# A hybrid decoder trunk: one mixer's last third moved one to two steps later against the feed-forward tiles of another block

## Chip, cores and metric

One Trainium2 chip, 8 NeuronCores, one sequence of the batch per core, the same program on each, no traffic between cores. The metric is device microseconds of the slowest core.

## What is computed

`x` is [8, 2048, 1024]. Four layers, each of a mixer and a feed-forward part, both with a residual, and a last norm:

```
h = rmsnorm(x); q,k,v,g,gk,u,rx,rg = split(h @ w_in)
y_gla = rmsnorm_head(gated_linear_attention(q,k,v,gk)) * silu(g)   # 4 heads, chunks of 64
y_s5  = rmsnorm(glu(s5(u)));   y_rg = rmsnorm(rg_lru(conv4(rx)) * gelu(rg))
x = x + concat(y_gla, y_s5, y_rg) @ w_out
h = rmsnorm(x); up, gv = split(h @ w_up)
x = x + (gelu(conv3(up)) * gv) @ w_down                              # D_FF 2816
```

## The kernel before

**Blocks and slots.** A core has 16 blocks: 4 layers times 4 pieces of 512 tokens, features on the 128 partitions. The mixer of block n = t + 1 is computed in the same slot t as the feed-forward part of block t. Slot -1 has the mixer of block 0 alone (the prologue), slot 15 the feed-forward part alone. A slot has NQ = 30 steps s on every engine, and each engine's program is written out in that order, step by step; semaphores (`Steps`) name what each one has done.

**Feed-forward.** Steps 0 to 21 are up steps: PE multiplies 8 tiles for the up half (`u`, PSUM bank s % 2) and 8 for the gate half (`g`, bank 2 + s % 2), 128x512 each; ScalarE (ACT) takes the up half out (`affine`, L864, and the copy `cyb`, L869), VectorE (DVE) adds two taps of the convolution (`up_conv`), ACT applies gelu, and DVE multiplies with the gate half (`gated`, step ('tt', j)) into `interm`. Step s writes banks that step s - 2 has used, so the up half waits for ('s0', s - 2) and the gate half for ('tt', s - 2). Steps 22 to 29 are down tiles i = 0 to 7: 22 matmuls over j each, into bank i % 2, which DVE adds to the residual in `XB` ('add', i), and ACT and DVE square and sum for the next layer's norm (`n1_square`, `n1_sum`). Weights of step s come in a ring of 4 buffers; the POOL queue loads step s + 4 when PE has done step s (`ring_load`).

**Mixer.** After the up step or down tile of step s, PE runs `mix(n, s)`; the same function of the other engines does its share in the same step. Here it matters from step 15 on. The attention runs in two pairs of heads p. `pv_inter(n, p, ..)` gives a pair's output in banks 4, 5 or 6, 7; ACT squares it ('so', p), PE sums the squares with ones ('ss', p), ACT's `visit` turns the sum into a factor ('gln', 'gex': Ln and Exp, between two loads of the activation table, since gelu is in another set), DVE's `gla_out` scales and gates into `Am`. DVE's ('n', i) are the norms of the two other groups. `oproj(n, i)`, i = 0 to 7, is the output projection, two of them a step, into banks 4, 5; DVE adds them to `XB` ('ad', i), ACT squares ('n2s', i), DVE sums (z1, z2, z3), PE sums over partitions (`n2_ones`), ACT gives the factor ('n2ln', 'n2ex') and DVE's `norm2` writes the 8 tiles of `Af`, for which up step 0 of the next slot waits. In step 22 PE calls `mix` in the middle of down tile 0, ahead of j = 20, where it starts to wait for ('tt', 20) and ('tt', 21).

DVE's order within a step is `mix`, `up_conv(s)`, `gated(s - 1)`, but for steps called late, whose `mix` comes last. ACT's is `mix`, `affine(s)`, `gelu(s - 1)`, `visit`, `n1_square`.

**Other queues.** POOL also loads the mixer's weight tiles (`tile_load` into `mring`): o6, o7 and those of the next block (rx, rg, u) when `oproj` has freed their place. The SP queue loads `Am` for the next block after `oproj` 7, stores the residual (`xs`) in four pieces in steps 24, 26, 28 and 29, and passes the tile `u` through memory (us, then 8 loads) for the state-space part, which PE uses in step 5 (`s5_in`).

**Set-up slots.** In slots t = 2, 6 and 10 (n % 4 == 3) the next layer's state-space matrices are made in steps 22 to 29: DVE groups b, xr, xi, er, ei, a (`SET_DVE`, `SET_DVE_2`), PE and ACT work (wh, kt, sin, cos). POOL clears two buffers in step 21, behind ('fm', 1, 1), the last of `gla_out`.

Of the kernel before, what the change touches and what calls it, by code (L numbers as in the profile page):

```python
# [14 lines left out]
NB = 16  # L15
NJ = 22
# [51 lines left out]
def build_program():  # L68
# [243 lines left out]
    def tensor_program(e):  # L312
# [108 lines left out]
        def mix(n, s):  # L421
# [78 lines left out]
            elif s == 12:  # L500
                act(n, 'tl1')
                scores(n, 0, 0)
            elif s == 13:
                act(n, 'sqs')
                dve(n, 'g3')
                for nm, b, q in (('nr', M0, 0), ('ns', M1, 2)):
                    for i in range(2):
                        ins = mm(B(b), onesb[:], SQ[:, q + i, :], i == 0, i == 1)
                    mx_pe.did(ins, n, nm)
                dve(n, ('P', 0, 3))  # L510
                scores(n, 0, 1)
            elif s == 14:
                dve(n, ('P', 0, 7))
                scores(n, 1, 0)
            elif s == 15:
                act(n, 'ln')
                e.wait_ge(mx_pool.h, mx_pool.at(n, ('R', 0, 7)))
                pv_inter(n, 0, 0)
                pv_inter(n, 0, 1)
                dve(n, ('P', 1, 3))  # L520
                scores(n, 1, 1)
            elif s in (16, 18):
                p = (s - 16) // 2
                act(n, ('so', p))
                dve(n, ('f', 0, 1) if p else ('P', 1, 7))
                for hl in range(2):
                    ins = mm(B((M0 if p else M2) + hl), onesb[:], SQ[:, 4 + hl, :], True, True)
                mx_pe.did(ins, n, ('ss', p))
            elif s == 17:
                e.wait_ge(mx_pool.h, mx_pool.at(n, ('R', 1, 7)))  # L530
                act(n, ('gln', 0))
                pv_inter(n, 1, 0)
                pv_inter(n, 1, 1)
            elif s == 22:
                dve(n, ('fm', 1, 1))
                dve(n, ('n', 3))
                oproj(n, 0)
                oproj(n, 1)
            elif 23 <= s <= 26:
                i = s - 23  # L540
                if i < 3:
                    dve(n, ('ad', i))
                    oproj(n, 2 * i + 2)
                    oproj(n, 2 * i + 3)
                else:
                    n2_ones(n)
# [35 lines left out]
        for t in slots:  # L582
            n, b = t + 1, t % 4
            for s in range(NQ):
# [19 lines left out]
                elif t >= 0:  # L604
# [8 lines left out]
                    for j in UPS:  # L613
                        if i == 0 and j == 20 and n < NB:
                            mix(n, s)
# [4 lines left out]
                if n < NB:  # L620
                    if t >= 0 and s == 0:
                        n1_ones(t - 1)
                    if t < 0 or s != NJ:
                        mix(n, s)
# [11 lines left out]
    def scalar_program(e):  # L636
# [38 lines left out]
        def mix(n, s):  # L675
# [53 lines left out]
            elif s in (16, 18):  # L729
                p = (s - 16) // 2  # L730
                pe(n, ('o', p, 1))
                mx_act.did(act(SQ[:, 4:6, :], ps[:, M0 + 2 * p:M0 + 2 * p + 2, :], AF.Square), n, ('so', p))
            elif 23 <= s <= 26:
                i = s - 23
# [5 lines left out]
            elif s == 27:  # L740
# [7 lines left out]
        def visit(n, s):  # L748
# [41 lines left out]
            elif s in (16, 18):  # L790
                p = (s - 16) // 2
# [133 lines left out]
    def vector_program(e):  # L925
# [240 lines left out]
        def mix(n, s):  # L1166
# [81 lines left out]
            elif s in (17, 20):  # L1248
                gla_out(n, (s - 17) // 3)
# [5 lines left out]
            elif 23 <= s <= 26:  # L1255
                i = s - 23
# [13 lines left out]
            elif s == 27:  # L1270
                own(n, ('ad', 3))
                norm2(n, 0, 4)
            elif s == 28:
                norm2(n, 4, 8)
# [65 lines left out]
        for t in slots:  # L1340
            n = t + 1
            for s in range(NQ):
                if t >= 0 and s == 0:
                    n1_sum(t - 1, 6)
                late = t >= 0 and 17 <= s <= 20
# [35 lines left out]
    def pool_program(e):  # L1381
# [38 lines left out]
        def mix(n, s):  # L1420
# [27 lines left out]
            elif s == 23:  # L1448
                tile_load(n, 'o6', (n, ('op', 0)))
                tile_load(n, 'o7', (n, ('op', 1)))  # L1450
            elif s in (24, 25, 26) and n + 1 < NB:
                for i, w in enumerate({24: ('rx0', 'rx1'), 25: ('rg0', 'rg1'), 26: ('u0', 'u1')}[s]):
                    tile_load(n + 1, w, (n, ('op', 2 * (s - 23) + i)))
# [31 lines left out]
    def sync_program(e):  # L1485
# [10 lines left out]
        def mix(n, s):  # L1496
# [16 lines left out]
            elif s == 26 and n + 1 < NB:  # L1513
# [119 lines left out]
```

## Time and profile before

| | |
|---|---|
| time, median of 3 runs | 3110.87 us (3108.62 to 3112.07) |
| profiled execution, its own time | 3110.43 us |
| its span, slowest core (core 5) | 3108.8 us; the cores 3096.6 to 3108.8 |
| busy, share of the span | PE 93%, DVE 69%, ACT 53%, POOL 22% |
| DMA | 507.69 MB, mean 163 GB/s |
| granted TensorE clock, mean | 0.980 on core 5 |

A row of a timeline has the start, the time during which it is busy, the engine, the line, the operation, out<-in, the shape and the count; in brackets the idle time of the engine before it and what ended it. Most rows of PE have line 314, that of the helper `mm`, so the tile names tell them apart: `Af,ring` is an up step, `interm,ring` a down tile, `Am,mring` a projection, `SQ,onesb` a sum over partitions, `PT,vtok` and `qT,Rb` the pair's output.

### The profile page before, as it was taken

What the parts mean: (1) busy time and instruction counts of PE and PEld (TensorE: products, weight loads), DVE (VectorE), ACT (ScalarE), POOL (GpSimd) and SP (SyncE); (2) the same over time, 40 slices, a digit from 0 to 9 for tenths busy, and PEclk for the clock granted to TensorE, in tenths of its full rate; (3) what the DMA queues carried; (4) which work ended last, traced back from release to release, by engine and by line L of the source; (5) the groups of instructions that cost most, each with busy time, mean ns of one, the idle gap of its engine ahead of it and who ended that gap; (6) DMA issues with size and microseconds to landing.
All of it is one profiled execution on the core that took longest, in us unless ns stands there. A gap on an engine that the chain in (4) does not pass through costs nothing.

```text
span 3108.8 us, 52410 instructions; the slowest of 8 cores (3096.6 to 3108.8 us)
## 1 busy us (share of the span) xinstructions
PE 2880.8 (93%) x17098; PEld 1301.4 (42%) x17098; DVE 2140.7 (69%) x3648; ACT 1645.0 (53%) x2441; POOL 670.5 (22%) x1196
## 2 busy tenths in 40 slices
PE   4479999999999999999999999999999999998998
PEld 1234444444444444444444444444444444443443
DVE  7667585688757667488775758668885766756664
ACT  6657364555636546364664636456463654735442
POOL 2212122131211212123121211213221121311210
PEclk9789999999999999999999999999999999999999
DMA  7679998989999899998989899898998989998887
GB/s 149 136 133 160 180 180 159 169 155 180 163 158 165 157 190 162 173 173 153 178 159 190 166 172 161 163 182 156 183 178 157 167 157 172 159 157 144 152 150 134
DMA packets 189045, 507.69 MB, mean 163 GB/s; under 512 B 52208, under 2 KB 58352, under 8 KB 182512
## 3 DMA queue, kind: packets, MB, share of 16 engines
q0 software_dynamic: 133488, 393.87, 78.5%
q1 hardware_dynamic: 55296, 110.49, 11.0%
q8 instruction: 146, 2.39, 0.3%
q14 instruction: 115, 0.94, 0.1%
HBM read 838.32 MB, written 53.48 MB: 287 GB/s over the span
## 4 chain that ended last, share of the span: by engine, by line
PE 64%; DVE 11%; DMA 10%; issue 6%; ACT 6%; SPq 2%; DVEq 0%; ACTq 0%; POOLq 0%
PE ps L314 64%; DMA ring<-w_up 5%; DMA u<-us 2%; ACT L650 2%; DVE fcv L935 2%; DMA us<-uT 2%; ACT fcv L638 2%; SPq L1487 1%; DVE interm L927 1%; ACT L653 1%; DVE sun_t L927 1%; DVE Pst L935 1%; DMA mring<-w_in 1%; ACT rstd L638 1%; DVE Af L935 1%
## 5 line engine op out<-in xcount | busy, mean ns | idle before, releaser
L314 PE MATMUL ps<-Af,ring 128*128 128x512 bf16 x5632 | 1298.3, 383 | 79.3 <-DVE interm L927 44.9
L314 PEld LDWEIGHTS ps<-Af,ring 128*128 128x128 bf16 x5632 | 533.6, 98 | 768.9 <-issue 179.8
L935 DVE SCALAR_TENSOR_TENSOR fcv<-ps,pp,fcv 128x511 f32<-128x511 f32 x704 | 523.9, 744 | 242.9 <-ACT cyb L869 240.9
L314 PE MATMUL ps<-Am,mring 128*128 128x512 bf16 x2816 | 648.5, 382 | 29.4 <-DVE Am L927 16.4
L314 PE MATMUL ps<-interm,ring 128*128 128x512 bf16 x2816 | 623.9, 379 | 1.9 <-DMA ring<-w_down 1.9
L638 ACT ACTIVATE fcv<-ps,pp 128x512 f32<-128x512 f32 x352 | 274.7, 780 | 493.9 <-PE ps L314 488.0
L1383 POOL DMA_DIRECT2D ring<-w_up x352 | 190.3, 541 | 1249.4 <-PE ps L314 1199.6
L927 DVE TENSOR_TENSOR XB<-XB,ps 128x512 f32<-128x512 f32 (+1 forms) x192 | 165.1, 865 | 395.3 <-PE ps L314 389.4
L314 PEld LDWEIGHTS ps<-Am,mring 128*128 128x128 bf16 x2816 | 274.4, 98 | 371.7 <-issue 50.7
L314 PEld LDWEIGHTS ps<-interm,ring 128*128 128x128 bf16 x2816 | 274.9, 98 | 331.7 <-issue 2.8
L638 ACT ACTIVATE fcv<-fcv 128x512 f32<-128x512 f32 x355 | 228.7, 644 | 40.7 <-DVE fcv L935 40.4
L927 DVE TENSOR_TENSOR interm<-fcv,ps 128x512 bf16<-128x512 f32 x352 | 238.5, 678 | 4.8 <-ACT fcv L638 4.8
L1383 POOL DMA_DIRECT2D mring<-w_in x288 | 152.3, 535 | 339.0 <-PE ps L314 327.5
L1383 POOL DMA_DIRECT2D ring<-w_down x128 | 67.7, 529 | 538.3 <-PE ps L314 538.3
L650 ACT ACT_TABLE_LOAD x141 | 180.9, 1283 | 2.6
L653 ACT ACT_TABLE_LOAD x133 | 170.6, 1283 | 4.3 <-PEq L69 1.1
L1418 POOL TENSOR_SCALAR Rb<-Pst,gsc 128x128 bf16<-128x128 f32 x224 | 133.1, 608 | 108.8 <-DVE Pst L935 107.4
L638 ACT ACTIVATE xc<-XB 128x1024 f32<-128x1024 f32 x32 | 33.8, 1057 | 212.9 <-DVE tw L927 118.9
L638 ACT ACTIVATE fcv<-XB 128x512 f32<-128x512 f32 x119 | 73.9, 621 | 119.7 <-DVE fcv L927 107.1
L314 PE MATMUL ps<-mring,Am 128*128 128x512 bf16 x512 | 121.4, 386 | 13.7 <-ACT vtok L657 8.7
L1383 POOL DMA_DIRECT2D mring<-w_out x128 | 67.8, 531 | 155.2 <-PE ps L314 135.6
L935 DVE SCALAR_TENSOR_TENSOR Af<-XB,pp,rstd 128x512 bf16<-128x512 f32 x128 | 87.5, 746 | 14.9 <-ACT rstd L638 13.9
(215 smaller groups left out, 2687.6 us busy)
## 6 DMA issues: line engine op xcount, KB each, us to landing
ring<-w_up POOLq DMA_DIRECT2D x352, 512.0 KB, 8.3
ring<-w_down POOLq DMA_DIRECT2D x128, 704.0 KB, 8.9
mring<-w_in POOLq DMA_DIRECT2D x288, 256.0 KB, 9.7
mring<-w_out POOLq DMA_DIRECT2D x128, 256.0 KB, 8.4
xs<-XB SPq DMA_DIRECT2D x48, 512.0 KB, 10.0
XB<-xs SPq DMA_DIRECT2D x12, 2048.0 KB, 12.2
Am<-hm SPq DMA_DIRECT2D x15, 1024.0 KB, 12.9
hm<-interm SPq DMA_DIRECT2D x13, 1024.0 KB, 12.1
```

Source lines behind the costliest of these rows:

```text
L314: return e.matmul(out, lhsT=lhsT, rhs=rhs, start=start, stop=stop, skip_group_check=True, **kw)
L638: return e.activation(out=out, in_=in_, func=func, **kw)
L650: e.preload_act_table(AF.Gelu_apprx_tanh)
L653: e.preload_act_table_set("natural_log_exp_and_others")
L927: return e.tensor_tensor(out=out, in0=in0, in1=in1, op=op)
L935: return e.scalar_tensor_tensor(out=out, in0=in0, scalar=scalar, in1=in1, op0=op0, op1=op1)
L1383: e.dma_start(out=out, in_=in_).then_inc(sig.h, 16)
L1418: mx_pool.did(e.tensor_scalar(out=Rb[p][:, c, :], in0=src, scalar1=gsc[:, p, c:c + 1], scalar2=None, op0=ALU.mult), n, ('R', p, c))
L1487: e.dma_start(out=out, in_=in_).then_inc(sig.h, 16)
```

## The change

The second pair's output, its squares, sum, visit and `gla_out` move by one or two steps (PE: output 17 to 18, sum 18 to 19; ACT: squares 18 to 19, visit 18 to 20; DVE: `gla_out` 20 to 22). `oproj` and all that follows it up to `norm2` move by one step on every engine, with the loads of POOL and SP that wait for it. Down tile 0 is no longer cut at j = 20: `mix` of step 22 comes after it, and has nothing left on PE. Step 20 is no longer among DVE's late steps.

```diff
@@ -519,25 +519,25 @@
                 scores(n, 1, 1)
-            elif s in (16, 18):
-                p = (s - 16) // 2
+            elif s in (16, 19):
+                p = (s - 16) // 3
                 act(n, ('so', p))
...
                 mx_pe.did(ins, n, ('ss', p))
-            elif s == 17:
+            elif s == 18:
                 e.wait_ge(mx_pool.h, mx_pool.at(n, ('R', 1, 7)))
...
                 pv_inter(n, 1, 1)
-            elif s == 22:
+            elif s == 23:
                 dve(n, ('fm', 1, 1))
...
                 oproj(n, 1)
-            elif 23 <= s <= 26:
-                i = s - 23
+            elif 24 <= s <= 27:
+                i = s - 24
                 if i < 3:
@@ -611,8 +611,6 @@
                     for j in UPS:
-                        if i == 0 and j == 20 and n < NB:
-                            mix(n, s)
                         if i == 0 and j >= 20:
@@ -620,8 +618,7 @@
                         n1_ones(t - 1)
-                    if t < 0 or s != NJ:
-                        mix(n, s)
+                    mix(n, s)
                     at = SET_PE_0 if t < 0 else SET_PE
@@ -726,18 +723,18 @@
                 mx_act.did(act(SQ[:, 2:4, :], yS[:], AF.Square, scale=0.5), n, 'sqs')
-            elif s in (16, 18):
-                p = (s - 16) // 2
+            elif s in (16, 19):
+                p = (s - 16) // 3
                 pe(n, ('o', p, 1))
                 mx_act.did(act(SQ[:, 4:6, :], ps[:, M0 + 2 * p:M0 + 2 * p + 2, :], AF.Square), n, ('so', p))
-            elif 23 <= s <= 26:
-                i = s - 23
+            elif 24 <= s <= 27:
+                i = s - 24
                 dve(n, ('ad', i))
...
                 mx_act.did(act(dst, XB[n % 2][:, 2 * i:2 * i + 2, :], AF.Square), n, ('n2s', i))
-            elif s == 27:
+            elif s == 28:
                 exp_set()
@@ -787,8 +784,8 @@
                 gelu_set()
-            elif s in (16, 18):
-                p = (s - 16) // 2
+            elif s in (16, 20):
+                p = (s - 16) // 4
                 exp_set()
@@ -1245,15 +1242,15 @@
                 chain(n, 1, 1)
-            elif s in (17, 20):
-                gla_out(n, (s - 17) // 3)
+            elif s in (17, 22):
+                gla_out(n, (s - 17) // 5)
             elif s in (18, 19):
...
                     mx_dve.did(stt_(Am[:, row + i, :], src[:, i, :], pcol(l, c0 + i), rstd[:, s - 18, :], ALU.mult, ALU.mult), n, ('n', 2 * (s - 18) + i))
-            elif 23 <= s <= 26:
-                i = s - 23
+            elif 24 <= s <= 27:
+                i = s - 24
                 pe(n, ('op', 2 * i + 1))
@@ -1267,10 +1264,10 @@
                     mx_dve.did(tt_(SQ[:, 0, :], xc[:, 0, :], xc[:, 1, :], ALU.add), n, 'z3')
-            elif s == 27:
+            elif s == 28:
                 own(n, ('ad', 3))
                 norm2(n, 0, 4)
-            elif s == 28:
+            elif s == 29:
                 norm2(n, 4, 8)
@@ -1342,7 +1339,7 @@
                     n1_sum(t - 1, 6)
-                late = t >= 0 and 17 <= s <= 20
+                late = t >= 0 and 17 <= s <= 19
                 if s == NJ and t >= 0:
@@ -1445,12 +1442,12 @@
                 tile_load(n, 'o5', (n, 'g3'))
-            elif s == 23:
+            elif s == 24:
                 tile_load(n, 'o6', (n, ('op', 0)))
                 tile_load(n, 'o7', (n, ('op', 1)))
-            elif s in (24, 25, 26) and n + 1 < NB:
-                for i, w in enumerate({24: ('rx0', 'rx1'), 25: ('rg0', 'rg1'), 26: ('u0', 'u1')}[s]):
-                    tile_load(n + 1, w, (n, ('op', 2 * (s - 23) + i)))
+            elif s in (25, 26, 27) and n + 1 < NB:
+                for i, w in enumerate({25: ('rx0', 'rx1'), 26: ('rg0', 'rg1'), 27: ('u0', 'u1')}[s]):
+                    tile_load(n + 1, w, (n, ('op', 2 * (s - 24) + i)))
 
@@ -1510,7 +1507,7 @@
                 move(x_l, XB[n % 2][:], x_d[n] if n < 4 else xs_d[n % 4])
-            elif s == 26 and n + 1 < NB:
+            elif s == 27 and n + 1 < NB:
                 e.wait_ge(mx_pe.h, mx_pe.at(n, ('op', 7)))
```

## Rows read from the trace of the kernel before

**Rows 1.** the page's first line.
```profile
span 3108.8 us, 52410 instructions; the slowest of 8 cores (3096.6 to 3108.8 us)
```

**Rows 2.** who PE waited for, core 5, 190 to 2480 us (us, times, longest).
```profile
PE ps L314 <- DVE interm L927: 33.1, 50, 1.6
PE ps L314 <- DMA ring<-w_up: 23.3, 9, 4.0
PE ps L314 <- DMA u<-us: 9.1, 4, 3.5
```

**Rows 3.** the same of core 0.
```profile
PE ps L314 <- DMA u<-us: 18.7, 11, 3.0
...
PE ps L314 <- DMA ring<-w_up: 5.2, 4, 1.7
```

**Rows 4.** timeline of PE, slot 4 (start us, us long, what).
```profile
1045.49 0.27 PE L314 MATMUL ps<-PT,vtok 128*128 128x128 bf16 x2
...
1047.01 3.63 PE L314 MATMUL ps<-Af,ring 128*128 128x512 bf16 x16
...
1058.60 5.39 PE L314 MATMUL ps<-Af,ring 128*128 128x512 bf16 x24 [1.55 <-DVE interm L927]
...
1063.82 4.48 PE L314 MATMUL ps<-interm,ring 128*128 128x512 bf16 x20
...
1068.14 3.62 PE L314 MATMUL ps<-Am,mring 128*128 128x512 bf16 x16
```

**Rows 5.** timeline of ACT, same stretch.
```profile
1050.38 1.28 ACT L653 ACT_TABLE_LOAD   x1
...
1051.67 1.11 ACT L638 ACTIVATE grs<-ps,epst 128x1024 f32<-128x1024 f32 x1
...
1055.25 0.78 ACT L638 ACTIVATE fcv<-ps,pp 128x512 f32<-128x512 f32 x1
```

**Rows 6.** timeline of DVE, same stretch.
```profile
1047.91 0.68 DVE L927 TENSOR_TENSOR interm<-fcv,ps 128x512 bf16<-128x512 f32 x1
...
1057.77 0.68 DVE L927 TENSOR_TENSOR interm<-fcv,ps 128x512 bf16<-128x512 f32 x1
...
1061.87 1.40 DVE L935 SCALAR_TENSOR_TENSOR tw<-ps,pp,grs 128x512 f32<-128x512 f32 x2
...
1066.95 0.69 DVE L927 TENSOR_TENSOR interm<-fcv,ps 128x512 bf16<-128x512 f32 x1 [0.30 <-ACT fcv L638]
```

**Rows 7.** timeline of DVE, end of the same slot.
```profile
1108.25 2.73 DVE L935 SCALAR_TENSOR_TENSOR Af<-XB,pp,rstd 128x512 bf16<-128x512 f32 x4
```

**Rows 8.** instructions of tile Am, 1062 to 1130 us: its load.
```profile
DMA to landing us min/median/max: 14.4/14.4/14.4
```

**Rows 9.** DMA share, 1062 to 1130 us in 40 slices, in tenths.
```profile
DMA  4899940798999999999999999999999999999999
```

**Rows 10.** timeline of PE, behind a long wait (slot 10's start).
```profile
2041.07 5.30 PE L314 MATMUL ps<-Af,ring 128*128 128x512 bf16 x16 [3.50 <-DMA ring<-w_up]
```

**Rows 11.** busy time, set-up slot 2: PE, PEld, DVE, ACT, POOL; clock, DMA.
```profile
684.00:743.00 59.00, 56.41 (x308) 27.16 (x307) 50.12 (x66) 24.86 (x28) 16.24 (x22) 1.00 0.98 176
```

**Rows 12.** timeline of the same stretch: DVE, ACT and PE.
```profile
722.71 0.69 DVE L927 TENSOR_TENSOR SQ<-xc 128x512 bf16<-128x512 f32 x1
...
732.80 0.64 ACT L638 ACTIVATE Ts<-angf 128x520 f32<-128x520 f32 x1
...
743.08 3.62 PE L314 MATMUL ps<-Af,ring 128*128 128x512 bf16 x16
```

**Rows 13.** timeline of the prologue: ACT, DVE and PE.
```profile
130.98 1.28 ACT L650 ACT_TABLE_LOAD   x1
...
139.93 1.28 ACT L653 ACT_TABLE_LOAD   x1
...
142.74 5.39 DVE L935 SCALAR_TENSOR_TENSOR Af<-XB,pp,fcv 128x512 bf16<-128x512 f32 x8 [7.61 <-ACT fcv L638]
...
152.33 6.08 PE L314 MATMUL ps<-Am,mring 128*128 128x512 bf16 x16 [16.43 <-DVE Am L927]
```


## The prediction, made before the changed kernel was run

> **What bounds the kernel now.** I read the page first: TensorE (PE) is busy nearly all of the 3108.8 us span [rows 1], so a microsecond counts only where PE stands still or waits its turn behind something. The second view is who PE waited for in slots 0 to 11 (a slot is one pass over t). Two causes carry it: the gated tile `interm` of VectorE (DVE), 33.1 us in 50 waits, and DMAs, w_up 23.3 and u 9.1 us on core 5 [rows 2]. On core 0 the same two DMAs cost 5.2 and 18.7 us [rows 3]: where one is short the other is long. Two tiles as far apart as the first up tile and `u` trade waits like this when both hang on one train of transfers; the reader is to see one late train, not two late tiles.
>
> The third view is the timeline of one ordinary slot. Its PE rows [rows 4] give the rates: 20 matmuls of down 0 take 1068.14 - 1063.82 = 4.32 us, 0.216 each, so an up step is 3.46, a down tile 4.75, a pair of `oproj` 3.46. The second `pv_inter` pair is 1047.01 - 1045.49 = 1.52. The longest wait of the up steps is the 1.55 us before 1058.60, in the gate half of step 20. ScalarE (ACT) and DVE rows of the same stretch [rows 5, 6] say why: the norm visit starts with a table load at 1050.38 and frees ACT only for the `affine` at 1055.25; 3.2 us after that DVE has finished the gated tile of the step before (1057.77 + 0.68), and PE goes on 0.15 later. The visit, not VectorE's load, sets these waits.
>
> **The change, part by part.** No instruction is added or removed; everything is order.
>
> Head of the tail (steps 17 to 23), by hand from [rows 4 to 6]. Gate half of step 18 needs tile 16, which DVE has at 1047.91 + 0.68 = 1048.6. Today the pair before step 18 covers that; moved behind it, PE waits until 1048.74, where today the same half begins anyway, and step 18 still ends at 1050.47. The pair now follows: to 1051.99. Step 19 then runs to 1055.44 without a wait (tile 17 is there at 1053.3), the norm sums (0.43) to 1055.87, step 20 to 1059.33 (tile 18 at 1057.2: ACT is free, the old 1.55 is gone), the gate half of step 21 to 1062.9. That is 0.9 earlier than 1063.82. But the visit now starts behind `gelu` 19, near 1059.2, takes the same 4.9 us and frees ACT at 1064.1, and `affine` 21 follows it. Tile 20 is ready 3.2 us later, at 1067.3; tile 21, by the distance of today's last two steps (1066.95 + 0.69 follows the conv by 1.6), at 1068.25. Down 0, now in one piece, reaches j = 20 at 1067.2: it waits 0.2 and 0.8 and ends at 1068.6. Today `oproj` 0 and 1 (3.46) stand there and cover it [rows 4]. Down 1 and `oproj` 0, 1 end at 1076.85; today the second `oproj` pair starts at 1068.14 + 3.46 + 0.43 + 4.75 = 1076.78. So the waits of 33.1 us are not saved, they move into down 0: +0.1 per slot, 15 slots, **+1.5 us**. Bounds: -2.8 per slot (33.1 / 12) if ACT does not bind, +1 if the last two tiles come 0.9 later. Cover of `gla_out`: its 2.6 us (1061.87 to 1064.47) now run under down 1, and `oproj` 0 needs them only at 1073.3, DVE has them near 1070.9.
>
> The Trainium skill ("ScalarE: Activation LUTs", What ACT_TABLE_LOAD costs) puts every switch of the table at 2.66 us, 1.38 of it a drain. The row has 1.28, with the next activation at 1051.67, right behind the load of 1050.38 [rows 5]; by the page's figure the two loads of the visit would hold `affine` 21 another 2.8 us, all of it in front of down 0's last tiles, 15 x 2.8 = 41 us; by the row it is 0.
>
> End of the slot, normal slots. All `oproj` pairs, the squares, sums and `norm2` come one step later, so from the end of the last `oproj` pair to the next slot's up 0 PE has 3 down tiles and the 3-matmul sum (14.9 us) instead of 4 (19.65). The chain from that same end to the last `Af` tile is 14.35 us in the trace (it ends at 1108.25 + 2.73 = 1110.98 [rows 7], with the pair ending at 1096.63), since its second half queues behind one addition and one sum that wait for the down tile; shifted by one tile it has the same shape. Margin: 14.9 - 14.35 - 0.15 = 0.4 us, today 5.1. I take 0; beyond it every 0.1 us costs 0.1 in each of 12 slots. The load of `Am` (SP queue) and of u0, u1 (POOL queue) start 4.75 later as well; `Am` takes 14.4 us to land [rows 8] and is first used 14.9 + 3.46 = 18.4 us after the pair, so 4 us remain; u0 comes 0.5 us after that use.
>
> The train of transfers. POOL loads ring tile s+4 only when PE has left step s. Down 0 now ends at 1068.6, not at 1071.9 behind `oproj` 0, 1: the loads of down 4 and on are issued 3.25 us earlier. The row of DMA shares shows that the engines have nothing to do just then (the digits 4, 0 and 7 between 1070.5 and 1075.6, 1.7 us each) and are full from there to the end of the window [rows 9], so an earlier start is an earlier end. Up 0's load is issued 3.4 us earlier too and no longer behind u0 and u1, which are 512 KB; its first use stays at 52.4 us after down 0. The `u` tile, served by the same train, gains the same. Worth: 3.25 us in each of the 9 ordinary slots among 0 to 11, where a wait of 1.5 us or more stands today in most, **-29 us**. Bounds: 0 if the engines' rate and not the start sets the landing, and 41 if all goes: 23.3 + 9.1 on core 5 plus what PE loses behind the long waits, where 16 matmuls take 5.30 instead of 3.61 us [rows 10, 12], five times 1.7. I take the shift of the start because the idle slice is in the row. The SP queue's second `xs` store now comes ahead of the `Am` load; both are off the sum.
>
> The Trainium skill ("DMA: Bandwidth & Descriptors", Issuing engines are not separate DMA queues) says that transfers of all issuing engines share the same 16 DMA engines and interleave. That agrees with two causes that trade waits [rows 2, 3]; by it the store moved forward takes engines from up 0's load. See the second rival.
>
> Set-up slots (t = 2, 6, 10). Here DVE is busy 50.12 of 59 us [rows 11] and PE already follows it. The set-up work keeps its steps while additions and norms move behind one group more of it. By hand: `gla_out` (2.5) goes ahead of the whole queue, tile 21 is 0.6 later; the sum `z3` (722.71 today [rows 12]) now stands behind the last set-up group too, and ends at 734.0; PE waits 3.7 us at `oproj` 2 and 2.1 at `n2_ones`. Then the sine with its two table loads (732.80 [rows 12]), which today follows the norm, comes ahead of it on ACT and holds `Ln` to 738.4; the KT copy behind costs PE 2.4 at kt1. `Af` is done at 747.5, up 0 starts at 748.45 against 743.08: +5.4 each, **+16.2 us**. Bounds: +3.1 (only `gla_out` and tile 21) and +7. POOL's two clears (5.3 us) now wait for the later `fm`, up to 696.3; down 3's load behind them is needed at 709, no cost.
>
> Prologue (t = -1), no down tiles, all latency. ACT runs the second visit before `pn_rstd(2)`: the first visit's last load starts at 130.98 and `pn_rstd(2)`'s at 139.93. Moved to steps 19 and 20, the visit falls behind it, so DVE's 8 `Af` tiles (142.74 [rows 13]) start near 135.1 and no longer stand in front of `gla_out`: **-7.7 us** at 152.33. The visit then runs under those tiles. Bounds 0 and -8.
>
> **Sum.** +1.5 - 29.3 + 16.2 - 7.7 = -19.3. The profiled execution took 3110.4 us around a span of 3108.8, and the median of the runs shown is 3110.9, so they are the same: 3110.4 - 19.3 = 3091.
>
> **The rivals.** (a) The waits at steps 17 to 21 really go, because `affine` 21 is not held. For: 33.1 us of waits [rows 2]. Against: 4.9 us of visit in front of it [rows 5]. 3091 - 1.5 - 41.4 (2.76 x 15) = 3048. (b) Slower: the landing of up 0 and `u` is set by the engines' rate, the earlier start is eaten by what now interleaves. For: shares of 9 over 50 us [rows 9]. Against: the idle slice. Then the relief is 0 and the time 3091 + 29 = 3120. The other terms add up to +10, so it decides the sign from where less than 10 us of the relief stays, 1.1 of the 3.25 per slot. (c) The margin of 0.4 at `Af` does not hold: one addition and sum more (1.3 us) in the chain costs 0.95 in 12 slots, 3102. (d) The change nets nothing: relief and set-up cancel, 3105 to 3116. (e) The table switch of 2.66 us, 3091 + 41 = 3132.
>
> **How the numbers follow.** My sum 0.62 (its own range 3077 to 3103), (a) 0.07, (b) 0.13, (c) 0.09, (d) 0.08, (e) 0.01. What a measurement of this kernel can tell from no change is 0.2%, 6.2 us: faster than 3104.7 is my sum, (a) and 0.07 of (c), 0.76; same is (d), 0.02 of (b) and 0.02 of (c), 0.12; slower is the rest of (b) and (e), 0.12. The range 3074 to 3112 leaves out (a) and most of (b) and (e).
>
> **What would show it.** Right: in an ordinary slot the waits for `interm` move from steps 19, 20 to down 0's j = 20, 21, about 1 us, and steps 15 to 17 keep theirs, the total near 30 us; w_up and u together fall from 32 us to under 10 on core 5; in set-up slots PE waits for XB (about 3.7) and SQ (2.1); `oproj` 0 of the prologue starts near 144.6. Wrong: w_up still above 15 us; waits for `Af` in every slot; u0's w_in late at the slot's start.

## The result, and the profile after

The changed kernel took 3130.14 us (median of four runs on one chip, beside 3111.47 us of the kernel before): ratio **1.0064 [1.0036, 1.0091]**, slower by 0.6%. One of the four (3464.95 us) had the cores of one die at a lower granted clock; it counts in no ratio here, and the median of the other three is 3126.44 us. Forecast were 3091.0 us and faster. The profiled execution took 3123.41 us.

```profile
span 3121.8 us, 52410 instructions; the slowest of 8 cores (3116.1 to 3121.8 us)
```

To see where the time went I cut each core's trace at the first weight load of down 0 in every slot, and took the median over the eight cores; slot t is the stretch from its down 0 to the next slot's. Differences to the kernel before, in us:

| part | forecast | after |
|---|---|---|
| prologue (to down 0 of slot 0) | -7.7 | -7.4 |
| ordinary slots, nine of 0 to 11 | -28.4 | -14.8 |
| set-up slots 2, 6, 10 | +16.5 | +32.4 (+11.7, +9.0, +11.7) |
| slots 12, 13 | +0.2 | +4.0 |
| slots 14, 15 | +0.1 | +1.0 |
| sum | -19.3 | +15.2 |

(Lines of the code are three lower than before: L924 is what L927 was; in e12 below they are one higher than before. The forecast of a line is the text's terms, with its +0.1 per slot spread over the slots.)

**An ordinary slot.** PE, slot 4 of the changed kernel, core 1; these rows answer to [rows 4] (start, us, what; in brackets idle before, and who ended it).

```profile
1045.65 1.89 PE L314 MATMUL ps<-Af,ring 128*128 128x512 bf16 x8 [1.35 <-DVE interm L924]
...
1052.79 7.22 PE L314 MATMUL ps<-Af,ring 128*128 128x512 bf16 x32
1059.85 4.90 PE L314 MATMUL ps<-interm,ring 128*128 128x512 bf16 x21
1065.36 5.25 PE L314 MATMUL ps<-interm,ring 128*128 128x512 bf16 x23 [0.61 <-DVE interm L924]
...
1103.90 9.66 PE L314 MATMUL ps<-interm,ring 128*128 128x512 bf16 x44
1113.40 3.62 PE L314 MATMUL ps<-Af,ring 128*128 128x512 bf16 x16
```

The 1.55 us in step 20 is gone and 0.61 us has come in down 0, after its 21 first matmuls, that is ahead of j = 21. ScalarE's visit is the reason, as in [rows 5]; VectorE's last two gated tiles follow it, and its last `Af` group ends 0.54 us ahead of up 0 (1110.13 + 2.73 against 1113.40), where 0.4 were worked out from [rows 7]:

```profile
1059.73 1.28 ACT L647 ACT_TABLE_LOAD   x1
1061.03 0.78 ACT L635 ACTIVATE fcv<-ps,pp 128x512 f32<-128x512 f32 x1
```
```profile
1064.53 0.69 DVE L924 TENSOR_TENSOR interm<-fcv,ps 128x512 bf16<-128x512 f32 x1 [0.30 <-ACT fcv L635]
...
1110.13 2.73 DVE L932 SCALAR_TENSOR_TENSOR Af<-XB,pp,rstd 128x512 bf16<-128x512 f32 x4
```

**Whom PE waited for**, core 5, 180 to 2500 us (us, times, longest), beside [rows 2]:

```profile
PE ps L314 <- DVE interm L924: 30.9, 49, 1.7
PE ps L314 <- DVE XB L924: 19.5, 6, 5.3
PE ps L314 <- DMA u<-us: 15.8, 10, 2.3
PE ps L314 <- DMA mring<-w_in: 7.3, 6, 1.7
PE ps L314 <- ACT KT L842: 5.9, 3, 2.1
```

The wait for w_up, 23.3 us before, is gone. But `u` has gone from 9.1 to 15.8 and w_in has come up. On core 0, where [rows 3] had 5.2 and 18.7, the changed kernel has u 17.8 and w_in 6.8: of its 24 us of DMA waits nothing has gone. The third line that was not there is XB, 19.5 us in six waits, two in each set-up slot.

**The hop of u.** SP's queue, core 5. Before, block 10, where up 0 had waited 3.3 us for w_up; then after, block 9, where it had not waited. Store, eight loads, first user:

```profile
1872.50 0.37 SPq L1487 DMA_DIRECT2D us<-uT  x1
1879.61 4.37 SPq L1487 DMA_DIRECT2D u<-us  x8
...
1896.57 1.10 PE L314 MATMUL ps<-u,WH 128*128 128x64 bf16 x32
```
```profile
1684.16 0.37 SPq L1484 DMA_DIRECT2D us<-uT  x1
1694.06 11.94 SPq L1484 DMA_DIRECT2D u<-us  x8
...
1711.16 1.09 PE L314 MATMUL ps<-u,WH 128*128 128x64 bf16 x32 [1.53 <-DMA u<-us]
```

The store takes 9.9 us instead of 7.1 until the loads go, and issuing the eight loads 11.9 instead of 4.4. From the store's issue to the last landing it is 20.7 and 26.8 us; PE comes 24.1 us behind the issue when nothing holds it (1896.57 - 1872.50). So the hop is a second, separate deadline. These two blocks are far apart in the spread. Over all cores and blocks 1 to 12 of the kernel before, the median hop is 22.9 us where PE had waited more than 2 us for w_up and 24.2 where it had not (19.2 to 27.3); in the changed kernel it is 26.0. So the missing wait at up 0 explains only a part of the longer hop.

**A third deadline.** `mring<-w_in` names the weights of the mixer's projections. Nearly all of its new waits stand at one place, `vproj` in step 4 (rows `mring,Am`): 7.4 us a core against 0.4 before, in 180 to 2500 us. POOL issues the load of v0 when PE has done projection u0, at the start of the slot, so this tile too hangs on PE. No experiment moved that load or its use; that the wait is of the same kind as u's is argued from the order of the program. One of these waits, core 5:

```profile
1700.18 3.61 PE L314 MATMUL ps<-mring,Am 128*128 128x512 bf16 x16 [1.08 <-DMA mring<-w_in]
```

What PE waited for in the nine ordinary slots, and how long it was busy, in each profiled execution (sum over the slots, mean of the eight cores, us; the experiments are told below):

| kernel | w_up | u | w_in | all idle time | busy |
|---|---|---|---|---|---|
| before | 16.8 | 7.3 | 0.9 | 61.8 | 1594.6 |
| changed kernel | 0.3 | 11.5 | 7.6 | 51.8 | 1591.4 |
| e1 | 0.9 | 9.2 | 13.8 | 58.9 | 1595.1 |
| e3 | 0.9 | 12.3 | 11.2 | 57.1 | 1593.7 |
| e10 | 0.8 | 9.2 | 10.9 | 53.6 | 1594.2 |
| e7 | 0.1 | 8.3 | 13.1 | 53.3 | 1594.3 |
| e8 | 3.9 | 12.3 | 3.7 | 55.2 | 1588.6 |
| e11 | 3.8 | 12.9 | 2.9 | 54.6 | 1588.9 |
| e5 | 0.0 | 0.0 | 8.5 | 41.0 | 1589.6 |
| e6 | 15.5 | 0.0 | 1.5 | 53.2 | 1592.5 |
| e12 | 2.8 | 0.4 | 2.7 | 39.6 | 1585.5 |
| e13 | 0.1 | 0.0 | 6.3 | 39.2 | 1589.6 |

In the changed kernel 16.5 us of w_up waits have gone, and 4.2 us at u and 6.7 us at w_in have come.

**A set-up slot.** Slot 6 of the changed kernel, core 1: PE, then VectorE and GpSimd, then ScalarE.

```profile
1432.46 3.62 PE L314 MATMUL ps<-Am,mring 128*128 128x512 bf16 x16
1437.28 4.91 PE L314 MATMUL ps<-interm,ring 128*128 128x512 bf16 x22 [1.20 <-DVE XB L924]
1447.50 5.96 PE L314 MATMUL ps<-Am,mring 128*128 128x512 bf16 x16 [5.31 <-DVE XB L924]
...
1485.08 1.05 PE L314 MATMUL ps<-E,sun_Bw 128*128 128x128 bf16 x16 [2.09 <-ACT KT L842]
1485.97 6.60 PE L314 MATMUL ps<-interm,ring 128*128 128x512 bf16 x22
1492.41 3.62 PE L314 MATMUL ps<-Af,ring 128*128 128x512 bf16 x16
```
```profile
1430.45 0.29 DVE L924 TENSOR_TENSOR sun_Bb<-sun_Bb,sun_w 128x128 f32<-128x128 f32 x1
...
1432.10 4.17 DVE L1026 CAST sun_Bw<-sun_Bb 64x128 bf16<-64x128 f32 x4 [0.17 <-DVE sun_Bb L924]
```
```profile
1429.87 1.81 POOL L1408 MEMSET sun_Bw<- 128x2048 bf16 x1 [10.38 <-DVE Am L924]
1431.62 3.51 POOL L1409 MEMSET sun_X<- 128x4096 bf16 x1
```
```profile
1476.15 1.28 ACT L848 ACT_TABLE_LOAD   x1
1477.45 0.64 ACT L635 ACTIVATE Ts<-angf 128x520 f32<-128x520 f32 x1
1478.10 1.28 ACT L647 ACT_TABLE_LOAD   x1
1479.39 1.28 ACT L650 ACT_TABLE_LOAD   x1
1480.69 0.69 ACT L635 ACTIVATE rstd<-ps,epst 128x512 f32<-128x512 f32 x1
```

Three things are to be read. Four casts take 4.17 us beside GpSimd's clear, nearly all of it the first one: it lasts 3.10 us and ends at 1435.20, 0.07 us behind the clear's end at 1435.13. The row has the shortest, the median and the longest in ns:

```profile
L1026 DVE CAST sun_Bw<-sun_Bb x4: 224/270/3100, 1432.1 to 1436.0; 64x128 bf16<-64x128 f32 x4
```

Before (slot 2, core 5) they started behind the clear's end:

```profile
686.51 3.51 POOL L1412 MEMSET sun_X<- 128x4096 bf16 x1
...
690.16 1.19 DVE L1029 CAST sun_Bw<-sun_Bb 64x128 bf16<-64x128 f32 x4 [0.17 <-POOL sun_X L1412]
```

Behind the 5.31 us wait 16 matmuls take 5.96 us instead of 3.62: the granted clock, column PEclk, is 0.60 of full speed in that stretch, so part of it ran at the lower level (1.2 GHz) and the rest at 2.4. And behind 2.09 us of KT the 22 matmuls of a down tile take 6.60 instead of 4.91. The windows (us, then busy PE, PEld, DVE, ACT, POOL; PEclk, DMA share, GB/s):

```profile
1447.50:1453.50 6.00, 6.00 (x17) 2.27 (x18) 5.40 (x5) 1.41 (x2) 0.53 (x1) 0.60 1.02 223
1485.00:1493.00 8.00, 7.92 (x41) 3.75 (x42) 4.89 (x9) 4.78 (x5) 0.00 (x0) 0.79 0.83 138
```

From down 0 to up 0 this slot takes 70.5 us; before it takes 59.1, and 64.6 were worked out. Over the three set-up slots (mean of the eight cores) PE's idle time rises from 21.3 to 41.1 us, 6.6 a slot, and its busy time from 540.7 to 552.2 us, 3.8 a slot; the mean granted clock there falls from 0.999 to 0.977, which by itself makes 540.7 us into 552.9.

**The prologue.** On core 5, the core of [rows 13], `oproj` 0 starts at 144.52 instead of 152.33, where 144.6 were forecast. The medians of the eight cores are 145.6 and 152.4.

```profile
144.52 5.38 PE L314 MATMUL ps<-Am,mring 128*128 128x512 bf16 x16 [6.09 <-DVE Am L924]
```

### The profile page after: what moved, and what is told of

Same layout as the page of the kernel before. It is cut to its first block, busy times and chain, and to the rows that moved or that the text cites. A ratio compares the mean times of both kernels' runs of the same rounds, so it can differ in the third digit from the quotient of the medians.

```text
span 3121.8 us, 52410 instructions; the slowest of 8 cores (3116.1 to 3121.8 us)
## 1 busy us (share of the span) xinstructions
PE 2890.1 (93%) x17098; PEld 1304.4 (42%) x17098; DVE 2152.1 (69%) x3648; ACT 1644.9 (53%) x2441; POOL 669.5 (21%) x1196
## 3 DMA queue, kind: packets, MB, share of 16 engines
q1 hardware_dynamic: 55296, 110.49, 11.5%
## 4 chain that ended last, share of the span: by engine, by line
PE 60%; DVE 12%; ACT 10%; DMA 8%; issue 7%; SPq 3%; DVEq 0%; ACTq 0%; POOLq 0%
PE ps L314 60%; DMA u<-us 3%; DMA us<-uT 3%; SPq L1484 3%; ACT L647 3%; DVE fcv L932 3%; ACT fcv L635 2%; ACT L650 2%; DVE interm L924 2%; DMA mring<-w_in 1%; ACT rstd L635 1%; DMA ring<-w_up 1%; DVE Pst L932 1%; DVE sun_t L924 1%; DVE Am L932 1%
## 5 line engine op out<-in xcount | busy, mean ns | idle before, releaser
L314 PE MATMUL ps<-interm,ring 128*128 128x512 bf16 x2816 | 632.4, 380 | 13.3 <-DVE interm L924 9.1
L924 DVE TENSOR_TENSOR XB<-XB,ps 128x1024 f32<-128x1024 f32 (+1 forms) x192 | 166.2, 865 | 353.0 <-PE ps L314 347.1
L924 DVE TENSOR_TENSOR interm<-fcv,ps 128x512 bf16<-128x512 f32 x352 | 238.6, 678 | 4.8 <-ACT fcv L635 4.8
L635 ACT ACTIVATE fcv<-fcv 128x512 f32<-128x512 f32 x355 | 228.8, 645 | 23.4 <-DVE fcv L932 22.9
L932 DVE SCALAR_TENSOR_TENSOR Af<-XB,pp,rstd 128x512 bf16<-128x512 f32 x128 | 87.6, 747 | 27.3 <-ACT rstd L635 27.3
## 6 DMA issues: line engine op xcount, KB each, us to landing
XB<-xs SPq DMA_DIRECT2D x12, 2048.0 KB, 12.3
```

Of the source, the lines that this page charges most:

```text
L314: return e.matmul(out, lhsT=lhsT, rhs=rhs, start=start, stop=stop, skip_group_check=True, **kw)
L635: return e.activation(out=out, in_=in_, func=func, **kw)
L924: return e.tensor_tensor(out=out, in0=in0, in1=in1, op=op)
L932: return e.scalar_tensor_tensor(out=out, in0=in0, scalar=scalar, in1=in1, op0=op0, op1=op1)
```

## The experiments

Every line of this table is one profiled execution cut as above (differences to the kernel before, in us), and the timed ratio to the kernel before on the same chip. The intervals are 0.5 to 0.8% wide, so a part of less than some 8 us is read from the slots and not from the ratio.

| kernel | prologue | ordinary | set-up | 12, 13 | 14, 15 | ratio |
|---|---|---|---|---|---|---|
| changed kernel | -7.4 | -14.8 | +32.4 | +4.0 | +1.0 | 1.0064 [1.0036, 1.0091] |
| e1 not in set-up blocks | -8.4 | -5.1 | +5.5 | +5.1 | -0.5 | 1.0002 [0.9971, 1.0033] |
| e2 in set-up blocks only | -0.3 | +1.0 | +32.5 | +1.0 | +0.9 | 1.0070 [1.0043, 1.0096] |
| e3 late casts | -9.6 | -7.7 | +24.9 | +4.5 | +1.3 | 1.0081 [1.0053, 1.0110] |
| e10 late casts and sine | -8.2 | -9.2 | +21.7 | +4.0 | +0.4 | 1.0028 [0.9994, 1.0061] |
| e8 down 0 in one piece only | -0.1 | -14.9 | +5.6 | +3.1 | -0.6 | 1.0013 [0.9973, 1.0053] |
| e5 changed, static u | -9.0 | -28.9 | +28.3 | -14.5 | +0.8 | 0.9958 [0.9927, 0.9989] |
| e6 before, static u | -1.5 | -8.7 | -1.7 | -16.1 | -0.9 | 0.9917 [0.9893, 0.9940] |
| e7 changed, u1 early | -5.1 | -10.3 | +32.2 | -8.7 | +1.2 | 1.0029 [0.9996, 1.0063] |
| e9 mixed | -7.0 | -13.2 | +3.9 | -6.3 | -0.9 | 0.9970 [0.9937, 1.0004] |
| e11 one piece, prologue moved | -8.4 | -14.4 | +8.4 | +3.6 | +1.3 | 0.9951 [0.9926, 0.9976] |
| e12 as e11, s5_in later | -9.0 | -34.6 | +1.5 | -5.7 | -0.1 | **0.9844 [0.9818, 0.9869]** |
| e13 changed, s5_in later | -8.7 | -31.0 | +27.9 | -5.3 | +0.9 | 0.9974 [0.9946, 1.0002] |

**Which blocks (e1, e2).** The change with a condition on the block: `d = int(n % 4 != 3)` in e1, `d = int(n in (3, 7, 11))` in e2, every moved step written as `s + d` (down 0 cut where d is 0). Block 15 keeps the old order in both.

```diff
-            elif s in (16, 18):
+            elif s in (16, 18 + d):
...
-            elif s == 22:
+            elif s == 22 + d:
```

> The change in the prologue and in every slot but the three set-up slots; in those the order of before. Theory S (the set-up slots alone carry the loss, the rest is a gain): slot by slot against before, prologue -7.4, slots 0 to 11 without set-up -15, slots 12 and 13 +4, last two +1: about -17, so 3094 us, ratio 0.994. Rival T (the later tail makes the transfers slower everywhere, and the loss has to show wherever the order is changed): 3110 or more, ratio 1.000 or above.

> The change in the three set-up slots alone, the order of before elsewhere. Theory S: +32 us, 3143, ratio 1.010, with about +10.8 in each of these slots and 0 elsewhere. Rival: my terms were right (+5.4 each) and the rest of the loss comes from how the slots act on each other: +16, 3127, ratio 1.005.

e2 gave the set-up term by itself, +32.5 us and hardly anything elsewhere. So the cost arises in these three slots and needs no change in the others. Its ratio, 1.0070, lies between the two that were expected (1.010 and 1.005); the slots decide. The parts do not add up exactly: in e1 the set-up slots keep the old order and are still 5.5 us longer, where 0 was expected. e1 gave 1.0002, near the rival: without the set-up blocks the change is worth nothing that can be measured, so the relief had to be tested too. Its ordinary slots gave -5.1 us where -15 was expected, and the table of waits shows where the rest is: 13.8 us at w_in, the most of all versions.

**Inside the set-up slot (e3, e10).** Both are the changed kernel. e3 puts the casts of `sun_Bw` behind the first `sun_t` group; e10 has that and the sine of the table behind the norm on ScalarE:

```diff
-    SET_DVE_2 = {22: ('xr0',), 23: ('xi0',), ...
+    SET_DVE_2 = {22: ('xr0', 'casts'), 23: ('xi0',), ...
-    SET_ACT = {... 27: ('sin',), 28: ('kt0', 'cos'), 29: ('kt1',)}
+    SET_ACT = {... 28: ('kt0', 'sin', 'cos'), 29: ('kt1',)}
```

> The changed kernel, in which the four casts into the cleared buffer come after the first two products of the next set-up group, so behind the end of the second clear. Theory M (VectorE's casts and GpSimd's clear slow each other when they run together: 4.17 us instead of 1.19): the four casts take 1.2 us again, each set-up slot is 3 us shorter, 9 us in all against the changed kernel, about 3120 of 3130. Rival (the casts are held by the wait for their own buffer, and moving them only moves the wait): set-up slots no shorter, 3130.

> The changed kernel with two things of its set-up slots taken apart: the four casts of sun_Bw behind the first sun_t group, so that they no longer run beside GpSimd's clear of sun_X, and the sine of the table (with its two table loads) on ACT in step 28 behind the norm and the copy kt0, not in step 27 ahead of the norm. Theory M (the set-up term of 32.4 us is what I had worked out, plus 3 us of slow casts and the lower clock behind the long wait): casts 1.3 us instead of 4.2, the longest PE wait for XB 3.8 us instead of 5.3, the wait for KT 0 instead of 2.1; set-up slots +4 to +7 each against the kernel before instead of +10.8, the time 12 to 20 us under the changed kernel's. Rival: the slots end by VectorE's queue alone (Af), and the sine moved makes no difference; then only the casts' 3 us show, -9.

The time from down 0 to up 0 in slots 2, 6 and 10, median of the cores: before 59.2, 59.2, 59.1; changed 68.5, 70.0, 70.2; e3 65.9, 66.7, 67.4; e10 65.0, 64.7, 65.6. The casts take 1.32 us again, and with both disturbances out the slot comes down to 64.7 to 65.6, near the 64.6 of the forecast. That nearness is in part luck: the forecast had the sine ahead of the norm and no slower clock, e10 has the sine behind it and 5.30 us instead of 3.62 for the 16 matmuls behind the XB wait. PE and VectorE of e10, slot 6, core 5:

```profile
1418.28 4.70 PE L314 MATMUL ps<-interm,ring 128*128 128x512 bf16 x21
...
1440.75 5.30 PE L314 MATMUL ps<-Am,mring 128*128 128x512 bf16 x16 [3.86 <-DVE XB L924]
...
1482.77 3.61 PE L314 MATMUL ps<-Af,ring 128*128 128x512 bf16 x16 [1.55 <-ACT KT L842]
```
```profile
1431.56 1.32 DVE L1027 CAST sun_Bw<-sun_Bb 64x128 bf16<-64x128 f32 x4 [0.24 <-DVE sun_t L924]
```

The wait at `oproj` 2 is 3.86 us, forecast 3.7. The KT wait did not vanish; it stands in front of up 0 with 1.55 us. e10's set-up slots are +8.1, +6.7 and +6.9 us, at or above the +4 to +7 expected, and its ratio, 1.0028, is lower than the changed kernel's with intervals that overlap. e3 reached its slots but not its time: 1.0081 against the changed kernel's 1.0064, intervals that overlap. Its profiled execution (3125.93 us) was the fastest of its runs. Its ordinary slots came out 7 us worse than the changed kernel's in that execution; 3.6 us of it are longer w_in waits, and what makes these differ between executions with the same order stays open.

**Which part carries the relief (e8).** The kernel before, and only the two places that cut down 0 taken out:

```diff
-                        if i == 0 and j == 20 and n < NB:
-                            mix(n, s)
...
-                    if t < 0 or s != NJ:
-                        mix(n, s)
+                    mix(n, s)
```

> The kernel before with one part of the change: down tile 0 in one piece, the first projection pair behind it. Theory D (the early end of down tile 0 starts the train of transfers 3.45 us earlier, and about half of it comes back as a later tile u): no wait for tiles 20 and 21 (ready 0.5 us before they are needed), waits for w_up gone, waits for u on every core, 1.6 us a slot: -19 in 12 slots, 3092, ratio 0.994. Rival (the relief came from the loads of the next block being later, not from the start): 0, 3111, waits for w_up as before.

The ordinary slots show -14.9 us, the changed kernel's -14.8. Its time, 1.0013 with an interval of 0.8%, decides nothing; e11, the same kernel with the prologue moved too, settles it below. So the earlier end of down 0 gives all that the change gives in ordinary slots. Moving the pair, the visit and the projection, with the loads that follow them, gives nothing there. It trades waits: with the old order (e8, e11) 3.8 us at w_up and 2.9 to 3.7 at w_in are left, with the moved steps (changed kernel, e1, e3, e10) at most 0.9 at w_up but 7.6 to 13.8 at w_in. u was waited for on every core, as expected, but the w_up waits had not gone entirely.

**The u tile taken off PE's path (e5, e6).** PE multiplies a constant tile in `s5_in` and waits for u only in step 9, in the changed kernel (e5) and in the kernel before (e6). The state-space output is not computed from u then.

```diff
-            e.wait_ge(u4_l.h, u4_l.after(8 * (n + 1)))
+            us4 = segb[:].rearrange("p (a h c) -> p a h c", a=8, h=2)
...
-    mm(..., WH[:, pr, h, ri, :], u4[:, pr, h, :], h == 0, h == 1)
+    mm(..., WH[:, pr, h, ri, :], us4[:, pr, h, :], h == 0, h == 1)
```

> The changed kernel, but in s5_in PE multiplies the constant tile segb instead of the tile u that has come back from memory; the transfers of u stay as they are and PE waits for them only in step 9 (the state-space result is therefore not the reference's). Theory U (the relief of up 0's wait was real, 3.3 us in each ordinary slot, and was given back at the u tile, whose hop through memory takes 26 us from the store's issue to the last landing when up 0 has not waited, and 20 us when it has): the u waits, 13.6 to 17.8 us on cores 0, 1 and 5 in 180 to 2500 us, go and nothing takes their place; the sum of the ordinary slots 0 to 11 against the kernel before goes from -14.8 to about -30, the time is 14 to 18 us under the changed kernel's, ratio to the kernel before near 1.001. Rival V (one train feeds every tile; a wait removed here comes back at the next loaded tile): w_in and w_up waits grow by what the u waits lose, ordinary slots stay at -15, ratio stays at 1.006.

> The same edit on the kernel before: PE reads a constant tile in s5_in and waits for u only in step 9. Theory U: where up 0 has waited 3.5 us the hop is over in 20 us and u has not been waited for; so without the u wait every slot is in the state in which up 0 is late: the w_up waits take the place of the u waits (w_up + u on core 0 23.9 us, on core 5 32.4 us before) and rise to 28 to 36 us on each core, the time changes by less than 6 us (ratio 0.998 to 1.002). Rival V: the w_up waits stay as they are and the u waits go, -9 on core 5 and -19 on core 0, ratio 0.995. The difference of this run and the run of the changed kernel with the same edit is what the earlier end of down 0 is worth without u: by theory U about -30 in ordinary slots, by V about -15.

e5: the ordinary slots go to -28.9 us, where the forecast had -28.4. w_up stays at nothing and w_in at 5 to 14 us a core (after: 6 to 12). Rival V, that the wait would come back at the next tile, is out for this wait. The ratio, 0.9958, is lower than the 1.001 expected, because slots 12 and 13 gave 18.5 us more as well. e6 missed the first expectation: the w_up waits did not rise. They lie otherwise on the cores (4.1 us on core 5, 28.5 on core 2, where they had been 23.3 and 14.8), but their mean in ordinary slots is 15.5 us against 16.8, and the u waits went, as rival V has it. The time fell by 0.8%, more than V's 0.5%: 16.1 us of it are in slots 12 and 13, where the hop takes 30 to 35 us in the kernel before. So u is a cost of its own in both kernels, and does not simply trade with w_up. Without u in either kernel the change is worth -20 us in ordinary slots (-28.9 and -8.7), not the -28.4 of the forecast; 8.7 us are what taking the u wait away gives without the change.

**The hop started earlier (e7), and its use moved later (e13).** Both from the changed kernel. e7 moves ScalarE's copy of u1 one step earlier as well.

```diff
             (e7, PE, step 0)
                 proj(n, 'u0', M1)
-            elif s == 1:
                 act(n, 'gkl')
                 proj(n, 'u1', M0)
+            elif s == 1:
```
```diff
             (e13, PE, steps 5 and 6; VectorE)
-                act(n, ('ti', 0))
-                s5_in(n)
             elif s == 6:
+                act(n, ('ti', 0))
+                s5_in(n)
...
-                late = t >= 0 and 17 <= s <= 19
+                late = t >= 0 and (s == 6 or 17 <= s <= 19)
```

> The changed kernel with the projection u1 in step 0 instead of step 1 on PE (its copy on ACT one step earlier too), so that the store of u is issued 3.5 us earlier, at +58.8 instead of +62.3 us after the end of down 0. Nothing else is moved. Theory U: the hop's 26 us then end before PE asks for u; u waits fall from about 16 to under 4 us a core, the time is 10 to 15 us under the changed kernel's, ratio near 1.002. Rival V: the landing is set by the train, u lands when it did and the waits stay, ratio 1.006. A cost on either: PE waits up to 0.3 us a slot for the copy gkl, or for w_in of u1.

> The changed kernel with the same single move of s5_in and nothing else. Theory U: u waits under 3 us a core, ordinary slots -27 against the kernel before (the relief that was forecast, -29.3), set-up slots still +29, total -12 to -18, ratio 0.995 to 0.997. Rival V: ordinary slots stay at -15, ratio 1.006.

e7: the store was issued 5.4 us earlier (9.1 us behind the start of up 0 instead of 14.5, medians on four cores), not 3.5, and the hop took 31.7 us instead of 26.1: u landed where it had landed in the changed kernel, to 0.2 us. PE's u waits went from 15.8 to 13.1 us on core 5, w_in's from 7.3 to 20.4. Here rival V held: the landing does not follow the issue. Its ratio, 1.0029, is near the 1.002 of the first expectation all the same, by luck: slots 12 and 13 gave 12.7 us, and the ordinary slots lost 4.5. e13: use moved by 3.5 us, and core 5 has no u wait left.

```profile
PE ps L314 <- DVE interm L924: 30.8, 49, 1.7
PE ps L314 <- DVE XB L924: 19.5, 6, 5.3
PE ps L314 <- ACT KT L842: 5.9, 3, 2.1
...
PE ps L314 <- DMA mring<-w_in: 3.2, 1, 3.2
```

Ordinary slots -31.0, set-up slots still +27.9, ratio 0.9974, 0.9% below the changed kernel's, where 0.995 to 0.997 was expected. So the relief is there as soon as nothing stands at u; 6.3 us at w_in are left.

**Versions (e9, e11, e12).** e9 is e1 with down 0 in one piece everywhere and u1 early. e11 is e8 with the moved steps in block 0 alone (`d = int(n == 0)`). e12 is e11 with e13's edit.

> The version that the findings so far point to: the steps are moved only in blocks that are not set-up blocks (n % 4 != 3), down 0 in one piece everywhere, u1 in step 0. Theory U, from the slot lengths of the runs before: prologue -8, ordinary slots -15 from the moved steps and -12 from the earlier u, set-up slots +5, slots 12 and 13 -3: -33, 3078 against 3111, ratio 0.990. If the u hop stays as it is (rival V): -20, ratio 0.9945.

> The kernel before with down 0 in one piece in every slot, and the steps moved in block 0 (the prologue) only. By the slots of the runs so far: prologue -8, ordinary slots -15, set-up slots +5, slots 12 and 13 +3: -15, ratio 0.995. If moving the pair, its visit and the projection is worth something of its own in ordinary slots, this kernel lacks it and ends above that; if it is worth nothing there, the ordinary slots are as those of the changed kernel (-15).

> As e11_one_piece_pro, and PE's s5_in (the first user of u) at the head of step 6 instead of the end of step 5, 3.5 us later; VectorE's step 6 takes its mix last, so that the convolution is not held. Theory U: the hop of 26 us now ends ahead of its use; u waits under 3 us a core in 180 to 2500, ordinary slots -25 to -30 against the kernel before, slots 12 and 13 -8 to -12, total -40, ratio 0.987. Rival V (waits at one train trade places): w_in and w_up take most of it, ratio 0.995.

e9 came out at 0.9970, above both of its cases (0.990 and 0.9945, the second inside the interval); its slots add up to -23.5 us, between them (-33 and -20). e11 came out at 0.9951 as expected, with ordinary slots at -14.4: the prologue and one piece are all that is good in the change. Its profiled execution (3114.36 us) is one of its slower ones, and its slots add up to -9.5 us only. e12 is faster than both kernels, 1.6% under the kernel before (the runs in its ratio took 3065.15 to 3074.59 us), with one move the change did not have. Its ordinary slots, -34.6 us, gave more than the -25 to -30 expected. Core 5, its slowest:

```profile
span 3073.0 us, 52410 instructions; the slowest of 8 cores (3049.4 to 3073.0 us)
...
PE ps L315 <- DVE interm L928: 34.3, 54, 1.6
PE ps L315 <- DMA ring<-w_up: 11.4, 7, 3.8
```

## Why the prediction was wrong, point by point

- **Head of the tail, +1.5.** Right as far as the rows show; the 1.5 us themselves are too small to be read alone. The waits for `interm` are not saved: 33.1 us before, 30.9 after, and 0.61 us of each slot's stand in down 0 ahead of j = 21, where 0.2 + 0.8 had been worked out.
- **End of the slot, 0.** Right, margin 0.54 us for 0.4; rival (c) is out. `Af` makes no new wait in ordinary slots.
- **Prologue, -7.7.** Right: -7.4, and `oproj` 0 of core 5 starts at 144.52 for 144.6.
- **Train of transfers, -29.3. Failed at the sentence "The `u` tile, served by the same train, gains the same".** The step about w_up held: its waits went, 16.8 to 0.3 us in the nine ordinary slots. But u has a hop of its own on SP's queue, and a deadline that hangs on PE: when PE comes to up 0 on time, it comes to u some 2 us too early, and often to v0 as well, whose load waits for PE in the same way. u was to gain and lost 4.2 us; w_in, which had no term in the sum, lost 6.7. So half of the relief or more was given back within the same slot: -14.8 in nine slots, and -5.1 to -9.2 in the other executions that keep the whole change there and leave u where it was. The sentence "where one is short the other is long" on [rows 2, 3] was read as one train with two signs; that was the warning, and I counted both waits as gained. The size was too high as well. The waits for w_up and u in these slots were 24.1 us in the mean of the cores (core 5, which I read, had more than most), and the busy time fell by only 3 to 5 us more (1594.6 before, 1591.4 in the changed kernel, 1589.6 in e5); 29.3 us were to be saved. e5 and e6 together put the relief without u at 20.2 us. That e5 (-28.9) and e13 (-31.0) come near the forecast is in part luck, as both also remove the u waits of the kernel before. The sign "w_up and u under 10 us on core 5" did not come: 15.8 us, all of it u. Slots 12 and 13 have the same fault: there the hop is longer still, and they are +4.0 instead of +0.2. Rival (b), relief zero, is nearer to the result than the forecast, but its mechanism was not the one: the loads of the rings did land earlier.
- **Set-up slots, +16.2. Mis-sized by half: +32.4.** The waits were nearly right in their sum, in part by luck, as it has the slow casts in it that the forecast did not have: 6.6 us a slot more idle time on PE, for 5.4. They lie otherwise, 1.20 and 5.31 us at XB for 3.7, and 0.5 in all at SQ for 2.1 a slot. The term that was missing is the slower clock behind them, 3.8 us a slot more busy time for the same matmuls. It was in the profile in [rows 10] and entered my bound of the relief, but not the price of the waits that I myself put into these slots. Of the waits, the casts, moved beside GpSimd's second clear, make 3 us (e3: down 0 to up 0 shorter by 2.6 to 3.3 us). The sine, which was in the forecast as 2.4 us at kt1, costs its wait and a slower clock behind it (e3 to e10: 0.9 to 2.0 us, most of it busy time). My upper bound of +7 a slot was therefore too low; measured are +9.0 to +11.7. "POOL's two clears: no cost" is where the casts were missed: I looked for who waits behind the clears, not for who runs beside them.
- **The sum.** The two terms missed by 14 and 16 us, slots 12 and 13 by 4; all three to the same side. -19.3 became +15.2. Rival (e) had named 3132 us, next to the measured 3130, but this is chance: its mechanism, 2.66 us for each table load, is not in the rows (1.28 us).

## What to carry to other kernels

A wait that is removed is a gain only to the next deadline: when two tiles wait in turn, work out for each its own landing against its own use with PE on time, and don't add up the waits. Take the waits from all cores and not from the one that shows them best. Price the long wait with what comes behind it: where 5 us of standing still were bought, 16 matmuls took 2.3 us more, and over a set-up slot 3.8. And when a block of work moves, ask not only who queues behind it but who now runs beside it on another engine.

## What the runs showed of the hardware that I had not expected

- **Casts beside a clear.** Four casts of 64x128 (f32 to bf16) take 4.17 us when they start 0.5 us into GpSimd's 3.51 us memset, 1.2 to 1.3 us elsewhere. The first of them lasts 3.10 us and ends 0.07 us behind the memset's end (1435.13), the other three then take 0.22 to 0.31 each. VectorE's small TENSOR_TENSOR beside the other memset takes its usual 0.29 us. The Trainium skill ("SBUF — State Buffer", Who interferes with whom) has a pair of ports that VectorE and GpSimd hold exclusively for a whole instruction: casts can need it, an operation with two SBUF inputs meets only a GpSimd operation that reads SBUF. By that page the cast can be held by the memset and the addition not; both rows agree. That the ports are the reason is the page's account: the rows show who waited, not for what.
- **A landing that does not follow its issue.** The same nine transfers took 20.7 us in a slot in which up 0 had waited, 26.8 us in one without that wait, 26.1 us in the median of the changed kernel and 31.7 us when issued 5.4 us earlier (e7); issuing the eight loads alone took from 4.4 to 11.9 us of SP's queue. Which of the transfers beside them does this was not separated. It stays open, and so does the spread of 10 us in the ordinary slots between like executions, of which the w_in waits (7.6 to 13.8 us) are the largest part.
- **Two table loads in a row.** 1478.10 and 1479.39 in the set-up slot: 1.28 us each, with no more between them. Rival (e) had weighed 2.66 us, the figure of the Trainium skill ("ScalarE: Activation LUTs", What ACT_TABLE_LOAD costs); the next activation stands at 1480.69, right behind the second load, so the rest isn't there and the measured 1.28 decides.
